# Side work of a projection spread over more units, and VectorE work of a chunk recurrence moved behind masks and into later slots

## The chip, the cores and the metric

The kernel runs on all 8 cores of one Trainium2 chip, each core with its own 32 of 256 tokens in the last part and with the full work of the parts ahead of it. Time is device microseconds (us) of the slowest core. An execution is profiled on its slowest core; for the kernel before that is core 1.

## The reference

The reference applies two transformer blocks to 256 tokens of width 2048. Cut to what matters here:

```python
# first block: mixing, output projection, MLP
x = x + concat([y_a, y_b, y_c]) @ w_out
h = rms_norm(x, mlp_norm)
x = x + square(relu(h @ w_mlp_in)) @ w_mlp_out
# second block: third projection, RWKV-7 both ways, attention
h = rmsnorm(x, norm1_w)
z_rwkv, q, k, v = split(h @ w_in_2)
z = z + mu_prev * (z_before - z) + mu_next * (z_after - z)        # centred shift
r, k, v, wl_f, wl_b, al_f, al_b, gl = split(z)
w_log = -softplus(-(w0 + tanh(wl) @ w2)) - 0.5                     # low-rank decay
a = sigmoid(a0 + al @ a2)                                          # low-rank rate
kk = normalised(k * k_k);  k_dir = k * (1 + (a - 1) * k_a)
def step(state, ...):                                              # per head 64 x 64
    sa = state @ (-kk_t)
    state = state * w_t + sa (x) (kk_t * a_t) + v_t (x) k_t
    return state, state @ r_t
x = x + concat([rwkv(...), attention(q, k, v)]) @ w_out_2
x = x + peer_ffn(rmsnorm(x, norm2_w))                              # expert rows by index
return rmsnorm(x, normf_w)
```

## The kernel before, in words

Activations lie transposed: channels on the partitions, tokens along a row. Each projection is cut into units of 128 output channels. A unit takes 2 weight blocks of 8 x 128 x 128 (8 blocks in `mlp_out`). SyncE loads a block (512 KB) into a ring of four (`wring`); ScalarE writes its upper half as bf16 and VectorE the rest (`split_block`, lines 454 and 806) into a ring of four (`sring`); TensorE multiplies three bf16 products for each 128 x 128 (lines 1440 to 1442) into one of two PSUM banks. VectorE empties the bank (`take_z`, line 1141, in the third projection), and only then may TensorE begin the unit after next (`freed`).

Each engine runs its own list in the order in which it is written. In the third projection (`w_in2`, 24 units) side work is hung on unit numbers: `take_z` on VectorE, `scale_z` on ScalarE, `between` on TensorE, each behind the unit's own work. Among it are:

- `own_inputs` (unit 2): the 34 token columns of this core are picked out of the residual and the norm by masks, for the narrow projection (`narrow`, lines 1593 to 1603). The narrow projection computes own queries, own receptance and own gate from 36 more blocks of 512 KB (`w_narrow`) in a ring of three, a pair of blocks behind each unit from `NARROW_FROM` on.
- `swap_lora` (unit 5), then the tanh on ScalarE (line 587), then `lora_sums` (line 1549) on TensorE behind units 6 to 9. The low-rank weights (`lora`, 3 MB) are requested by ScalarE's queue at the end of the MLP (line 554).
- decay sums, log decays, keys, the norm of the keys, and the products with decays and rates (units 8 to 23). `turn_own` turns the own receptance and gate by matmuls behind the last unit.

Then the recurrence is done in five slots (`ORDER`), each a chunk of 64 tokens in a direction: slots two and four of the program's numbering hold own tokens. `g` counts the slots in the order of the run. For each slot TensorE makes the triangle products (line 1706), transposes (1721, 1729), pair products (1742), the inverse of a triangular matrix in five levels (1749), and the products with the state (1802, 1803, 1812, 1820). VectorE's list for a slot: start of the inverse (line 1249), masks on the pair products (1256, 1257), a level factor for each half and level (1262), copies, and behind the slot the state update: line 1275 twice, then `SP_ + PCM` and, for the second and third, copies under the two masks `swapped` and `unswapped` (lines 1278 to 1287). Pieces of attention and of the own receptance hang on (`g`, level): `shift_own` and `decayed_r` at (0, 0) and (0, 2). GpSimd makes the level masks of the triangles (line 780) and, ahead of level mask 4, the decayed state for the next update, for which it waits for `bd_done`. SyncE loads 32 tiles of 1 MB for the tail; tile 6 goes where the state lay and waits for `bd_done` of the third update.

## Time and profile before

| | us |
|---|---|
| median of 3 runs (1724.96 to 1726.34) | 1725.69 |
| the profiled execution | 1722.88 |
| its span, core 1 | 1721.1 |
| spans of the 8 cores | 1705.3 to 1721.1 |

| engine | busy us of the span | share |
|---|---|---|
| TensorE, matmuls | 1477.4 | 86% |
| TensorE, weight loads | 1219.1 | 71% |
| VectorE | 918.7 | 53% |
| ScalarE | 676.4 | 39% |
| GpSimd | 176.1 | 10% |

The share of a span is a mean over stages. The places that matter are those where TensorE has pauses, and these are read from its rows in order of time: a row with a number in brackets says how long the engine was idle ahead of it and what ended the idle time. "issue" there stands for a start that the profile puts down to nothing. The granted clock of TensorE is a share of 2.4 GHz.

### The profile page before, as it was taken

What the parts mean: (1) busy time and instruction counts of PE and PEld (TensorE: products, weight loads), DVE (VectorE), ACT (ScalarE), POOL (GpSimd) and SP (SyncE); (2) the same over time, 40 slices, a digit from 0 to 9 for tenths busy, and PEclk for the clock granted to TensorE, in tenths of its full rate; (3) what the DMA queues carried; (4) which work ended last, traced back from release to release, by engine and by line L of the source; (5) the groups of instructions that cost most, each with busy time, mean ns of one, the idle gap of its engine ahead of it and who ended that gap; (6) DMA issues with size and microseconds to landing.
All of it is one profiled execution on the core that took longest, in us unless ns stands there. A gap on an engine that the chain in (4) does not pass through costs nothing.

```text
span 1721.1 us, 34166 instructions; the slowest of 8 cores (1705.3 to 1721.1 us)
## 1 busy us (share of the span) xinstructions
PE 1477.4 (86%) x15070; PEld 1219.1 (71%) x15070; DVE 918.7 (53%) x1303; ACT 676.4 (39%) x965; POOL 176.1 (10%) x174
## 2 busy tenths in 40 slices
PE   7999999999999999999999998889978878523223
PEld 6888888888888888788888887666777766100000
DVE  5555786665565655445454556466655422253442
ACT  4444644455555555444444443454433333010000
POOL 0000001210000000000000000000035310032331
PEclk9999999999999999999999999899989898655555
DMA  7765556666666666566666667767630162979997
GB/s 221 245 199 175 172 160 182 200 195 207 199 205 198 203 203 202 177 198 202 203 200 204 198 203 215 241 231 247 200 108 2 53 220 100 339 264 338 343 335 276
DMA packets 85029, 355.65 MB, mean 207 GB/s; under 512 B 9232, under 2 KB 11664, under 8 KB 72336
## 3 DMA queue, kind: packets, MB, share of 16 engines
q1 hardware_dynamic: 71856, 277.40, 52.1%
q0 software_dynamic: 9216, 67.11, 11.3%
q10 hardware_dynamic: 3808, 8.93, 1.7%
q8 instruction: 119, 1.95, 0.4%
q14 instruction: 30, 0.25, 0.1%
HBM read 353.15 MB, written 0.26 MB: 205 GB/s over the span
## 4 chain that ended last, share of the span: by engine, by line
PE 75%; DMA 13%; DVE 6%; issue 2%; ACT 1%; another core or an unknown queue 1%; SPq 0%; POOL 0%; ACTq 0%; POOLq 0%; DVEq 0%
PE ps L1440 20%; PE ps L1441 20%; PE ps L1442 20%; DMA arena<-in_u_tab,arena 5%; PE ps L1749 4%; DMA arena<-in_v_tab,arena 4%; DMA arena<-in_w_narrow 2%; DMA wring<-in_w_tail 1%; DMA wring<-in_w_in 1%; PE ps L1677 1%; DVE arena L1381 1%; PE ps L1438 1%; DVE sring L806 1%; PE ps L1889 1%
## 5 line engine op out<-in xcount | busy, mean ns | idle before, releaser
L806 DVE TENSOR_TENSOR sring<-wring,sring 128x1024 bf16<-128x1024 f32 x418 | 511.5, 1227 | 495.5 <-ACT sring L454 494.9
L454 ACT ACTIVATE sring<-wring 128x1024 bf16<-128x1024 f32 x418 | 439.4, 1054 | 422.4 <-PE ps L1442 402.4
L1440 PE MATMUL ps<-hbuf,sring 128*128 128x256 bf16 x2064 | 565.3, 274 | 10.8 <-DVE aux L1141 9.5
L1441 PE MATMUL ps<-hbuf,sring 128*128 128x256 bf16 x2064 | 564.9, 274 | 0.0
L1442 PE MATMUL ps<-hbuf,sring 128*128 128x256 bf16 x2064 | 564.8, 274 | 0.0
L1440 PE MATMUL ps<-arena,sring 128*128 128x256 bf16 x1280 | 349.6, 273 | 4.0 <-DVE arena L966 4.0
L1441 PE MATMUL ps<-arena,sring 128*128 128x256 bf16 x1280 | 349.5, 273 | 0.0
L1442 PE MATMUL ps<-arena,sring 128*128 128x256 bf16 x1280 | 349.5, 273 | 0.0
L1440 PEld LDWEIGHTS ps<-hbuf,sring 128*128 128x128 bf16 x2064 | 202.7, 98 | 54.5 <-issue 17.9
L1441 PEld LDWEIGHTS ps<-hbuf,sring 128*128 128x128 bf16 x2064 | 202.8, 98 | 24.1
L1442 PEld LDWEIGHTS ps<-hbuf,sring 128*128 128x128 bf16 x2064 | 202.8, 98 | 24.1
L1889 PE MATMUL ps<-arena 128*32 128x512 f32 x256 | 59.8, 1036 | 138.9 <-DMA arena<-in_v_tab,arena 76.3
L1889 PEld LDWEIGHTS ps<-arena 128*32 128x32 f32 x256 | 7.1, 142 | 191.4 <-DVE arena L1385 130.7
L1440 PEld LDWEIGHTS ps<-arena,sring 128*128 128x128 bf16 x1280 | 125.5, 98 | 18.9 <-DVE arena L966 4.3
L1442 PEld LDWEIGHTS ps<-arena,sring 128*128 128x128 bf16 x1280 | 125.5, 98 | 14.8
L1441 PEld LDWEIGHTS ps<-arena,sring 128*128 128x128 bf16 x1280 | 125.5, 98 | 14.7
L1381 DVE CUSTOM_DVE_ANT_0 arena<-arena 128x2048 f32<-128x2048 f32 x32 | 73.3, 2292 | 99.9 <-DMA arena<-in_u_tab,arena 99.4
L1749 PE MATMUL ps<-arena 64*64 64x64 f32 x2400 | 85.1, 230 | 20.4 <-DVE arena L1257 9.7
L1749 PEld LDWEIGHTS ps<-arena 64*64 64x64 f32 x2400 | 80.5, 145 | 29.4 <-issue 18.1
L721 ACT ACTIVATE arena<-arena 128x4 f32<-128x4 f32 x8 | 1.7, 207 | 176.9 <-DVE arena L1381 176.9
L548 ACT ACTIVATE aux<-aux 128x256 f32<-128x256 f32 x64 | 26.7, 417 | 103.4 <-DVE aux L975 103.4
L748 POOL TENSOR_TENSOR aux<-xT 128x256 f32<-128x256 f32 x32 | 24.8, 776 | 379.0 <-DVE xT L836 379.0
(392 smaller groups left out, 1176.4 us busy)
## 6 DMA issues: line engine op xcount, KB each, us to landing
wring<-in_w_in SPq DMA_DIRECT2D x136, 512.0 KB, 4.5
wring<-in_mlp_in SPq DMA_DIRECT2D x128, 512.0 KB, 4.1
wring<-in_mlp_out SPq DMA_DIRECT2D x128, 512.0 KB, 4.2
arena<-in_w_narrow SPq DMA_DIRECT2D x36, 512.0 KB, 6.2
wring<-in_w_out SPq DMA_DIRECT2D x32, 512.0 KB, 4.1
wring<-in_w_tail SPq DMA_DIRECT2D x8, 1024.0 KB, 8.9
hbuf<-in_w_tail SPq DMA_DIRECT2D x8, 1024.0 KB, 12.8
sring<-in_w_tail SPq DMA_DIRECT2D x8, 1024.0 KB, 16.1
```

The lines of the kernel that those rows point to most:

```text
L454: S_.activation(sv[:, n % RING, 0], wv[:, n % RING], ACT.Copy).then_inc(hi_done, 1)
L548: S_.activation(sqr[:, r], rl[:, r], ACT.Square)
L748: G_.tensor_tensor(n_sq[:, r], x3[:, 2 * i + r], x3[:, 2 * i + r], ALU.mult).then_inc(sq_chunk, 1)
L806: V.tensor_tensor(sv[:, n % RING, 1], wv[:, n % RING], sv[:, n % RING, 0], ALU.subtract).then_inc(lo_done, 1)
L1381: V.tensor_tensor_reduce(out=junk, in0=rows[:, e % GATHERS], in1=hb, scale=1.0, scalar=0.0, op0=ALU.mult, op1=ALU.add, accum_out=dots[:, j ...
L1438: ins = mm(out, wv[:, b % RING, k], h32[:, kt], start=first, stop=last)
L1440: mm(out, sv[:, b % RING, 0, k], hi(kt)[:, at], start=first, stop=False)
L1441: mm(out, sv[:, b % RING, 0, k], lo(kt)[:, at], start=False, stop=False)
L1442: ins = mm(out, sv[:, b % RING, 1, k], hi(kt)[:, at], start=False, stop=last)
L1677: ins = mm(ps[TO * q:TO * q + TO, bank, 0:tile.shape[-1]], lhs, tile[:, q], start=first, stop=last)
L1749: ins = mm(out[b:b + HD, (c % 4) * HD:(c % 4 + 1) * HD], lhs[b:b + HD], rhs[b:b + HD], start=True, stop=True)
L1889: ins = mm(ps[TO * q:TO * q + TO, 0, :], gelu_spread[:, j], rows[:, e % GATHERS, 512 * q:512 * q + 512], start=j == 0, stop=j == SLOTS - 1)
```

## The change

It does the following:

- In the MLP: 2 of the 3 MB of low-rank weights are requested by SyncE behind block 64 of `mlp_out`; ScalarE requests the first third at the end of the MLP as before. The buffer lies 1536 words later.
- The narrow projection begins behind unit 6 (5 before); its first three blocks are requested together behind block 15. The turn of the own queries, ScalarE's copies and the second request of constants move by one or two units with it.
- `own_inputs` comes in three parts, at units 2, 3 and 4.
- The norm of the keys comes one unit earlier; the second swap comes in two halves (units 19 and 20); `GG * lw` moves from unit 17 to 18; `B_` moves from unit 23 to 22. TensorE waits for two of the three preparations ahead of the first triangles, and GpSimd too; `turn_own` stands behind the first triangles.
- `shift_own` is cut in two, at (1, 3) and (2, 0), and `decayed_r` goes to (2, 4). Two scalings of (0, 3) go to (0, 4).
- The state update behind slot g is `state_sum` behind the masks of slot g + 1, and `state_kept` ahead of its level 1.

```diff
-NARROW_FROM = 5
+NARROW_FROM = 6
@@ SyncE
-                    if name == "w_in2" and k % 2:
-                        for i in (k - 16, k - 15):
-                            if i >= 0:
-                                load_narrow(i)
-            for i in range(UNITS["w_in2"] * 2 - 15, NARROW):
+                    if name == "mlp_out" and k == 64:
+                        sp.dma_start(words(16896, 4096), A["lora"][:, 2048:6144]).then_inc(lora_in, 16)
+                    if name == "w_in2" and k == 15:
+                        for i in range(NARROW_HELD):
+                            load_narrow(i)
+                    if name == "w_in2" and k % 2 and k >= 21:
+                        load_narrow(k - 18)
+                        load_narrow(k - 17)
+            for i in range(UNITS["w_in2"] * 2 - 17, NARROW):
@@ ScalarE
-            act.dma_start(words(13312, 6144), A["lora"]).then_inc(lora_in, 16)
+            act.dma_start(words(14848, 2048), A["lora"][:, 0:2048]).then_inc(lora_in, 16)
...
@@ VectorE, third projection
-                if u == 2:
-                    own_inputs()
+                if 2 <= u < 5:
+                    own_inputs(u - 2)
...
                 if u == 17:
+                    key_norm_root()
                     summed_keys()
                 if u == 18:
-                    key_norm_root()
+                    key_norm_factor()
+                    grown_keys()
                 if u == 19:
-                    key_norm_factor()
+                    v.wait_ge(z_done, SHIFTED)
+                    swap_chunks(V0, 4)
                 if u == 20:
-                    v.wait_ge(z_done, SHIFTED)
-                    swap_chunks(V0)
+                    key_norm()
+                    swap_chunks(V0 + 4, 4)
                 if u == 21:
-                    key_norm()
                     decayed_keys()
                 if u == 22:
                     rates_times_keys()
-                if u == 23:
                     v.wait_ge(e_ready, 2)
                     V.tensor_tensor(B_, by64(aa), by64(lw), ALU.mult).then_inc(prep_done, 1)
+                if u == 23:
                     v.wait_ge(e_ready, 3)
@@ VectorE, recurrence
-                if (g, l) == (0, 0):
+                if (g, l) == (1, 3):
                     shift_own()
-                if (g, l) == (0, 2):
+                if (g, l) == (2, 0):
+                    shift_own_next()
+                if (g, l) == (2, 4):
                     decayed_r()
...
                     rsqrt(r_y, r_m, r_s, r_y, None)
+                if (g, l) == (0, 4):
                     V.scalar_tensor_tensor(flat(qa), flat(qa), gq8, r_y[:, 0:256], ALU.mult, ALU.mult)
...
+            def state_sum(g):
+                v.wait_ge(dl_used, 2 * g + 2)
+                if g == 0:
+                    V.tensor_tensor(BD, SP_, PCM, ALU.add).then_inc(bd_done, 1)
+                else:
+                    link(V.tensor_tensor(PCM, SP_, PCM, ALU.add))
+
+            def state_kept(g):
+                if g == 1:
+                    V.tensor_scalar(held, PCM, unswapped, None, ALU.mult)
+                    V.tensor_scalar(BD, PCM, swapped, None, ALU.mult).then_inc(bd_done, 1)
+                    v.wait_ge(bd_done, 2)
+                if g == 2:
+                    link(V.scalar_tensor_tensor(BD, PCM, swapped, held, ALU.mult, ALU.add))
+                    V.tensor_scalar(held, PCM, unswapped, None, ALU.mult).then_inc(bd_done, 1)
...
+                if 1 <= g < 4:
+                    state_sum(g - 1)
                 for l in range(5):
+                    if l == 1 and 1 <= g < 4:
+                        state_kept(g - 1)
...
@@ TensorE
-            turn_own()
...
-            pe.wait_ge(prep_done, 3)
-            pe.wait_ge(nar_act, NAR_ACT["window1"])
+            pe.wait_ge(prep_done, 2)
+            pe.wait_ge(nar_act, NAR_ACT["r1_copied"])
+            triangles(ORDER[0])
+            turn_own()
```

Three places in the order of instructions. First VectorE's list in units 2 and 3 of the third projection, before; L806 is the split of a weight block, L1141 empties the bank, the two lines behind it are the centred shift, and the rows from L996 on are `own_inputs`:

```order
L806 TENSOR_TENSOR sring<-wring,sring 128x1024 x2
L1141 TENSOR_TENSOR aux<-ps,aux 128x256
L986 SCALAR_TENSOR_TENSOR arena<-aux,par,arena 128x255
L989 SCALAR_TENSOR_TENSOR arena<-aux,par,arena 128x255
L996 TENSOR_SCALAR arena<-xT,tail_cst 128x16x33
L998 SCALAR_TENSOR_TENSOR arena<-xT,tail_cst,arena 128x16x33 x3
L996 TENSOR_SCALAR arena<-xT,tail_cst 128x16
L998 SCALAR_TENSOR_TENSOR arena<-xT,tail_cst,arena 128x16 x2
L996 TENSOR_SCALAR aux<-aux,tail_cst 128x33
L998 SCALAR_TENSOR_TENSOR aux<-aux,tail_cst 128x33 x3
```

The same place after the change, where L810 is the split and L1156 empties the bank:

```order
L810 TENSOR_TENSOR sring<-wring,sring 128x1024 x2
L1156 TENSOR_TENSOR aux<-ps,aux 128x256
L990 SCALAR_TENSOR_TENSOR arena<-aux,par,arena 128x255
L993 SCALAR_TENSOR_TENSOR arena<-aux,par,arena 128x255
L1017 TENSOR_SCALAR arena<-xT,tail_cst 128x16x33
L1018 SCALAR_TENSOR_TENSOR arena<-xT,tail_cst,arena 128x16x33
L810 TENSOR_TENSOR sring<-wring,sring 128x1024 x2
L1156 TENSOR_TENSOR aux<-ps,aux 128x256
L990 SCALAR_TENSOR_TENSOR arena<-aux,par,arena 128x255
L993 SCALAR_TENSOR_TENSOR arena<-aux,par,arena 128x255
L1020 SCALAR_TENSOR_TENSOR arena<-xT,tail_cst,arena 128x16x33
L1021 SCALAR_TENSOR_TENSOR arena<-xT,tail_cst,arena 128x16x33
```

Two of the wide operations stand behind the splits and the scaling of unit 3; the small ones follow in unit 4.

Second, VectorE's list from the end of the second slot into the third, before; L1275 takes the state sums, L1280 to L1283 are the state update, L1249 starts the inverse, L1257 are the masks, L1262 the level factors:

```order
L1198 TENSOR_TENSOR arena<-ps,xT 128x512
L1275 TENSOR_TENSOR xT<-ps,xT 128x512 x2
L1280 TENSOR_TENSOR xT<-xT 128x1024
L1282 TENSOR_SCALAR arena<-xT,tail_cst 128x1024
L1283 TENSOR_SCALAR xT<-xT,tail_cst 128x1024
L1249 TENSOR_TENSOR arena<-arena 128x512
L1257 TENSOR_TENSOR arena<-ps,xT 64x4x64 x4
L1262 TENSOR_TENSOR arena<-arena,ps 128x256 x4
```

After the change the start is L1287, the masks are L1295, the level factors L1304, and the update is L1266, L1271 and L1272; L1043 and L1044 are the second part of the own receptance:

```order
L1215 TENSOR_TENSOR arena<-ps,xT 128x512
L1317 TENSOR_TENSOR xT<-ps,xT 128x512 x2
L1287 TENSOR_TENSOR arena<-arena 128x512
L1295 TENSOR_TENSOR arena<-ps,xT 64x4x64 x4
L1266 TENSOR_TENSOR xT<-xT 128x1024
L1304 TENSOR_TENSOR arena<-arena,ps 128x256 x2
L1043 TENSOR_TENSOR arena<-xT,arena 128x320
L1044 TENSOR_TENSOR aux<-aux,arena 128x320
L1271 TENSOR_SCALAR arena<-xT,tail_cst 128x1024
L1272 TENSOR_SCALAR xT<-xT,tail_cst 128x1024
L1304 TENSOR_TENSOR arena<-arena,ps 128x256 x2
```

The start and the masks are ahead of all three operations of the update; two of these and two more stand between the level factors.

Third, TensorE's list from the end of the third projection into the first slot, before; L1613 and L1614 turn the own receptance and gate, L1706 are the triangles, L1721 and L1729 transposes, L1742 pair products:

```order
L1442 MATMUL ps<-hbuf,sring 128x256
L1613 MATMUL ps<-cst,xT 128x34 x4
L1614 MATMUL ps<-cst,arena 128x34
L1613 MATMUL ps<-cst,xT 128x34 x4
L1614 MATMUL ps<-cst,arena 128x34
L1706 MATMUL ps<-arena 64x64 x16
L1721 MATMUL ps<-cst,arena 128x128 x4
L1729 MATMUL ps<-cst,arena 128x128 x8
```

After the change, where L1633 are the last narrow blocks, L1735 the triangles, L1643 and L1644 the turn:

```order
L1472 MATMUL ps<-hbuf,sring 128x256
L1633 MATMUL ps<-arena 34x128 x16
L1735 MATMUL ps<-arena 64x64 x16
L1643 MATMUL ps<-cst,xT 128x34 x4
L1644 MATMUL ps<-cst,arena 128x34
L1643 MATMUL ps<-cst,xT 128x34 x4
L1644 MATMUL ps<-cst,arena 128x34
L1750 MATMUL ps<-cst,arena 128x128 x4
```

A pair of narrow blocks has come behind the last unit, and the triangles stand ahead of the turn.

## Rows read from the trace of the kernel before

**Rows 1.** Stretches: us, busy us (instructions) per engine, granted clock, DMA share, GB/s

```profile
820.00:1040.00 220.00, 220.00 (x2017) 197.19 (x2016) 110.21 (x104) 92.88 (x94) 15.12 (x20) 1.00 0.68 201
1078.00:1082.00 4.00, 4.00 (x22) 2.91 (x21) 3.57 (x5) 1.76 (x4) 0.00 (x0) 0.56 0.88 288
1249.00:1260.00 11.00, 9.69 (x144) 9.09 (x144) 5.46 (x10) 3.15 (x6) 8.55 (x8) 0.70 0.97 318
1270.00:1272.00 2.00, 2.00 (x43) 2.00 (x41) 0.00 (x0) 0.98 (x3) 0.00 (x0) 0.50 0.04 8
```

**Rows 2.** DMA issues of the page: count, KB each, us to landing

```profile
wring<-in_mlp_out SPq DMA_DIRECT2D x128, 512.0 KB, 4.2
```

**Rows 3.** TensorE, third projection: start, us, line, operands [idle before, releaser]

```profile
1066.09 0.28 PE L1440 MATMUL ps<-hbuf,sring 128*128 128x256 bf16 x1 [3.06 <-DVE aux L1141]
...
1076.70 0.39 PE L1440 MATMUL ps<-hbuf,sring 128*128 128x256 bf16 x1 [5.20 <-DVE aux L1141]
...
1086.89 1.05 PE L1593 MATMUL ps<-arena 128*32 128x512 f32 x4 [2.42 <-DMA arena<-in_w_narrow]
...
1092.04 1.92 PE L1593 MATMUL ps<-arena 128*32 128x512 f32 x4 [4.10 <-DMA arena<-in_w_narrow]
...
1099.77 3.20 PE L1549 MATMUL ps<-arena 128*128 128x192 f32 x24
...
1250.31 1.98 PE L1706 MATMUL ps<-arena 64*64 64x64 f32 x32 [2.96 <-DVE arena L998]
```

**Rows 4.** ScalarE, third projection: a weight block's upper half, and the tanh

```profile
1061.60 1.06 ACT L454 ACTIVATE sring<-wring 128x1024 bf16<-128x1024 f32 x1 [4.52 <-DMA wring<-in_w_in]
...
1090.30 0.63 ACT L587 ACTIVATE arena<-arena 128x512 f32<-128x512 f32 x1 [1.25 <-DVE arena L1071]
```

**Rows 5.** DMA issues between 1040 and 1064 us

```profile
wring<-in_w_in SPq DMA_DIRECT2D x7, 512.0 KB, 9.5
arena<-in_lora ACTq DMA_DIRECT2D x1, 3072.0 KB, 16.6
```

**Rows 6.** VectorE, third projection, units 2 to 5

```profile
1064.47 1.23 DVE L806 TENSOR_TENSOR sring<-wring,sring 128x1024 bf16<-128x1024 f32 x1 [0.56 <-ACT sring L454]
1065.61 0.42 DVE L1141 TENSOR_TENSOR aux<-ps,aux 128x256 f32<-128x256 f32 x1
...
1066.86 0.49 DVE L996 TENSOR_SCALAR arena<-xT,tail_cst 128x528 f32<-128x528 f32 x1
1067.38 2.38 DVE L998 SCALAR_TENSOR_TENSOR arena<-xT,tail_cst,arena 128x528 f32<-128x528 f32 x3
...
1073.31 0.73 DVE L1018 TENSOR_TENSOR arena<-arena,aux 128x544 f32<-128x544 f32 x1
...
1088.04 0.35 DVE L1066 TENSOR_SCALAR arena<-arena,tail_cst 128x256 f32<-128x256 f32 x1
```

**Rows 7.** TensorE, recurrence, its waits in slot one and at each change of slot

```profile
1268.43 1.86 PE L1749 MATMUL ps<-arena 64*64 64x64 f32 x42 [3.22 <-issue]
...
1282.42 1.57 PE L1749 MATMUL ps<-arena 64*64 64x64 f32 x32 [3.07 <-DVE arena L1262]
...
1295.99 3.42 PE L1749 MATMUL ps<-arena 64*64 64x64 f32 x64 [1.10 <-DVE arena L1257]
...
1331.78 3.68 PE L1749 MATMUL ps<-arena 64*64 64x64 f32 x64 [3.49 <-DVE arena L1257]
...
1368.46 1.12 PE L1749 MATMUL ps<-arena 64*64 64x64 f32 x16 [4.06 <-DVE arena L1257]
```

**Rows 8.** Chain that ended last, state update at two changes of slot: start, us

```profile
1291.97 1.74 DVE xT L1278
...
1363.23 2.18 DVE xT L1286
```

**Rows 9.** VectorE, first operation of `shift_own`

```profile
1260.52 1.32 DVE L1027 TENSOR_TENSOR aux<-arena,par 128x320 f32<-128x320 f32 x1
```

**Rows 10.** VectorE's waits, 1250 to 1440 us: total us, times, longest

```profile
DVE arena L1262 <- PE ps L1749: 62.4, 27, 8.1
```

77 lines of the change are left out of this document (37 added, 40 removed).

## The prediction, made before the changed kernel ran

> **What bounds the kernel now.** I read the busy times by stretch first. Through the last stretch of the MLP TensorE is busy 220.00 of 220 us at full clock [rows 1], so nothing that the change does there can gain; it can only lose. From about 1045 us (third projection, `w_in2`) to 1440 us (the chunk recurrence of the RWKV mixer) it is different: the list of TensorE's idle times [rows 3, 7] shows pauses of 1 to 5 us ahead of the matmuls that wait, and the other stretches of [rows 1] show what comes with them: behind a pause the granted clock stands at 0.5 to 0.6, the lower level (1.2 GHz), for about 4 us. At full clock 2017 matmuls took 220 us, 0.109 us each [rows 1]; between 1078 and 1082 only 22 ran in 4 us. So a pause of 3 us or more costs itself and some 2 us behind it. The change works in just these stages. From about 1450 us on, the output and query tiles and then the expert rows are waited for; the change has no edit there, and I let that tail move with its start.
>
> **The front of the third projection.** A unit is 48 matmuls, 48 x 0.109 = 5.2 us. Unit 3 ended at 1063.0 (1066.09 - 3.06), the first low-rank product behind unit 6 began at 1099.8 [rows 3]. That is 36.8 us for three units (15.7) and one pair of narrow blocks (1.1): 20 us lost, in four pauses (3.06, 5.20, 2.42, 4.10) and two low stretches.
> Their causes: (a) ScalarE waited 4.52 us for a weight block at 1061.60 [rows 4]; in that window a block landed after 9.5 us, beside the 3 MB of low-rank weights that took 16.6 us [rows 5], where 4.2 us is the median in the MLP [rows 2]. (b) VectorE was in `own_inputs` from 1066.86 to 1074.04 [rows 6], 7.2 us in one piece ahead of the split and of the scaling that frees the bank. (c) The first narrow blocks were requested too late, two waits on DMA.
> After the change, walked with the same durations: only 1 MB is left at the start (1 MB at the 288 GB/s of [rows 1] is 3.6 us, against 11 for three), so blocks 8 and 9 are there when ScalarE is free at 1057, and unit 4 starts at 1063 without a wait. `own_inputs` comes as 0.5 + 0.8, 2 x 0.8, and about 4.2 us [rows 6] behind units 2, 3 and 4. VectorE then runs without a break: split of 10 and 11 until 1065.8, bank of unit 3 free at 1066.2 (unit 5 wants it at 1068.1), splits of 12 and 13 until 1071.9, bank of unit 4 at 1072.3 (unit 6 wants it at 1073.4). Both in time, so unit 6 ends at 1078.6. Three narrow blocks are requested near 1066 and are there.
> What is late next: the low-rank products behind unit 6 need the tanh, that needs the swap of the low-rank rows, and VectorE reaches it only after the last part of `own_inputs` (1077.6), two splits of 1.23 each, unit 5's scaling and shift (1.3, from 1065.61 to 1066.86 in [rows 6]): 1081.4. Swap and tanh took 1090.30 + 0.63 - 1088.04 = 2.9 us [rows 4, 6], so the products start near 1084.6, a new pause of 6 us, with a low stretch of 2.4 behind it. Loss in the new order 6.0 + 2.4 = 8.4 against 20: **gain 11.5**. Bounds: without the new pause 20; if blocks still come late, as at 1061, 8.
> From unit 7 to unit 22 nothing gets shorter. Narrow blocks, their requests and their use move by one unit together, and the long VectorE piece behind unit 10 stays, and so do the two waits for a narrow block that follow it. The key norm, one unit earlier, keeps its distance to its partners. I count 0 (bounds -2 to +2). VectorE has two splits, scaling and shift (3.8 us) in each unit; the growth product now shares unit 18 with the norm factor, as it shared unit 17 before.
>
> **The end of the projection.** TensorE waited 2.96 us at 1250.31 [rows 3] for VectorE's last products, and the clock over 1249 to 1260 was 0.70 [rows 1]: with 0.5 as the low level that is a good half of 11 us low, some 2 us of it lost on the path. Now the product with the rates stands behind unit 22, under the 5.2 us of unit 23 and its narrow pair; the picked decays are not waited for by TensorE, and the triangles run while ScalarE copies the gate rows. The transposes of the window hide its copies. **Gain 4.8** (bounds 3 to 5.5).
>
> **The own receptance out of slot one.** VectorE began `shift_own` at 1260.52 [rows 9] and TensorE waited 3.22 us at 1268.43 [rows 7]; that row says "issue", but its start is the end of the first level factor behind `shift_own`. The clock was at 0.50 right after (43 matmuls in 2 us) [rows 1], 1.7 us lost. The two scalings (256 and 512 columns, together some 1.1 us by the 0.73 for 544 columns in [rows 6]) that go behind the last level's factor shorten the 3.07 at 1282.42 [rows 7] by as much. **Gain 6.0**. The moved pieces (1.5 us behind level 3 of slot two, 1.0 behind level 0 of slot three, 0.8 behind its level 4) lie in VectorE's waits on TensorE. If that cover is gone they cost 3.3 together; bounds 2.5 to 6.5.
>
> **State update behind the masks.** The chain of waits runs through one VectorE operation over 1024 columns from slot one to two, and through three such at each of the next two changes of slot, 1.74 and 2.18 us in the two that stand in [rows 8], with the factor start and the masks behind them, and TensorE was idle 1.10, 3.49 and 4.06 [rows 7]. After the change the factor start and the masks follow the state products directly:
> - one to two: TensorE goes on at 1294.9, where its products end; its 64 start products took 3.42 with a low clock, 2.0 to 2.4 are enough: 1.1 + 1.4 = 2.5.
> - two to three: idle 3.49 and 1.7 of the low stretch behind it (its start products took 3.68 for 2.0 to 2.4, and the stretch outlasts them): 5.2.
> - three to four: idle 4.06, 0.3 more inside the masks, and 2.0 of the low stretch: 6.4.
> The moved work: the sum (1.2 alone, 1.75 beside GpSimd) now delays the first level factor by up to 1 us, under TensorE's attention work of 1 to 1.9 us. The two masked copies (about 2 alone, by 0.49 for 528 columns in [rows 6]; 3.5 at the 1.74 of [rows 8]) stand ahead of level 1's factor, where VectorE waits 62.4 / 27 = 2.3 us for each pair of products [rows 10]: 0 to 1.1 of a pause in slot three, I take 0.6. 0.7 more for masks that still come singly. **Gain 14.1 - 1.3 = 12.8**; bounds: 5 (the moved work comes back as waits) and 14.
> Behind it in queues: GpSimd's decay of the state waits for it and must end ahead of level 3, two levels later; SP's request of tiles 6 and 7 waits for the third update, some 10 us later against TensorE. They are needed at level 3 of slot four; 2 MB at 288 GB/s are 7.3 us, under two levels and four output tiles. No cost; up to 5 if that fails.
>
> **Two megabytes in the MLP.** A block period is 24 x 0.109 = 2.62 us. A request leaves four periods less the split (1.06 in [rows 4], 1.23 in [rows 6]) ahead of its need, 8.2 us, and landing takes 4.2 [rows 2]; the converted ring holds 5.4 more: 9 us of cover. 2 MB at 288 GB/s are 7.3 us; at the 201 GB/s of [rows 1] 10.4. I take 0, bound -4 (1.4 and a low stretch). The Trainium skill, "DMA: Bandwidth & Descriptors" (Queues, rings and completion order), says that each DMA engine consumes the descriptors of one ring in order, and shares between rings by turns. By that rule the transfer stands whole ahead of the next block on SP's ring, not beside it as ScalarE's did; the trace of before has no such case on SP's ring. The 7.3 us above take it so; sharing would give less.
>
> **Sum.** 11.5 + 0 + 4.8 + 6.0 + 12.8 + 0 = 35.1 us. The profiled execution took 1722.9 us (span 1721.1 and 1.8 around it): 1687.8. It ran 2.8 under the median of 1725.7, so the median comes to 1690.6.
>
> **Rivals.**
> - The moved state work comes back as waits (the masked copies and GpSimd's decay late at levels 1 and 3) and the clock still falls. For it: only 2.3 us of wait at a level. State gain 5 for 12.8, receptance 4: 1700.
> - The late low-rank part remains or the new pause is longer: front gain 5: 1697.
> - The 2 MB stop TensorE in the MLP, more than once as the ring refills, 8 us: 1699. For it: DMA share 0.68 already. Against: 9 us cover.
> - Slower: VectorE becomes the bound of the third projection. Each unit has 3.8 us of splits, scaling and shift, and side work of 2 to 4 us; if it paced units 4 to 23, all the side work that now lies beside TensorE would come out. It turns slower from 35 / 20 = 1.8 us lost per unit, and at 2.2 gives 1735. Against it: total side work is about 50 us, with 24 x 3.8 = 91 it fits in the 187 us of the stage.
> - The change does not do what it says (a wait I have not seen holds the same places): within 0.2%.
>
> **Numbers.** Forecast 1690.6, chance 0.50 (own range 1685 to 1696); state work back 0.16; front 0.14; MLP 0.09; slower 0.02; no change 0.02; more gain than the sum (no new pause at the tanh) 0.07, 1682. 0.2% (3.5 us) is what a measurement can tell. Range 1683 to 1703. Faster 0.96, same 0.02, slower 0.02.
>
> **What would show it.** Right: no TensorE wait at unit 4 and 5, one of about 6 us ahead of the first low-rank product; no wait ahead of the triangles; none of 3 us in level 1 of slot one; no waits on masks over 1 us; the clock near 1.0 from 1290 on. Wrong: a pause in the MLP; VectorE waited for at levels 0 and 1; tile 6 waited for.

## The result and the profile after

The changed kernel took 1696.66 us (median of three runs, 1696.06 to 1698.01) against 1725.33 for the kernel before on the same chip: ratio 0.9838, 95% interval [0.9819, 0.9858]. That is 28.7 us less by the medians, where 35.1 were forecast. The profiled execution took 1696.06 us. A fourth execution took 1867.79 us with the cores of one die at a lower granted clock; most kernels here have such slow executions too, and they are left out of all times, ratios and profiles below.

The spans of the cores, after (us from the first to the last instruction, and TensorE's mean granted clock):

```profile
core 1: 1688.1 us, clock 0.915
core 4: 1678.5 us, clock 0.921
core 7: 1694.2 us, clock 0.916
```

Core 1, the slowest before (1721.1), became 33.0 us faster, and core 7 (1694.2) now ends last. Since another core sets the end, I read means over the eight cores: 1715.5 before, 1687.2 after, 28.3 less, about the whole result. The table holds such means, worked out from the first or last instruction of the same lines on every core. Front: last residual addition of the MLP to the first low-rank product. Middle: to the start of VectorE's emptying of the bank of unit 23. End: to the first product of the inverse. Recurrence: to the last one. Tail: the rest of the span. Each ratio is to the kernel before on the same chip.

| kernel | ratio, interval | front | middle | end | recurrence | tail |
|---|---|---|---|---|---|---|
| before | 1 | 55.5 | 145.7 | 11.7 | 173.9 | 286.1 |
| changed | 0.9838 [0.9819, 0.9858] | 40.3 | 150.0 | 9.2 | 159.0 | 285.7 |
| changed_again | 0.9838 [0.9818, 0.9858] | 40.3 | 151.4 | 10.2 | 159.2 | 288.5 |
| undo_state | 0.9897 [0.9882, 0.9912] | 40.3 | 151.1 | 9.9 | 168.3 | 289.5 |
| undo_own | 0.9866 [0.9851, 0.9881] | 40.3 | 152.5 | 9.2 | 163.9 | 291.6 |
| undo_inputs | 0.9873 [0.9833, 0.9913] | 42.6 | 147.5 | 9.1 | 160.0 | 290.5 |
| undo_lora | 0.9857 [0.9839, 0.9875] | 44.8 | 151.3 | 10.8 | 158.4 | 287.2 |
| swap_early | 0.9844 [0.9829, 0.9859] | 41.4 | 152.3 | 10.0 | 158.3 | 289.2 |
| narrow_pool | 0.9785 [0.9757, 0.9813] | 40.3 | 140.0 | 9.5 | 158.7 | 288.7 |
| tiles_spread | 0.9849 [0.9833, 0.9865] | 40.3 | 149.5 | 9.3 | 158.0 | 288.7 |
| tanh_early | 0.9813 [0.9800, 0.9826] | 36.1 | 150.1 | 10.0 | 158.9 | 290.0 |
| decay_late | 0.9828 [0.9811, 0.9845] | 40.3 | 150.7 | 9.4 | 157.1 | 289.7 |
| tiles_held | 0.9829 [0.9816, 0.9841] | 40.3 | 151.5 | 9.4 | 150.6 | 298.8 |
| best | 0.9720 [0.9708, 0.9733] | 36.1 | 138.9 | 9.3 | 155.7 | 289.6 |

The tail differs by up to 6 us among kernels that do the same there, so I take it, as an estimate, that a total resolves some 3 us and a stage (front, recurrence) about 1; between the two profiles of the changed kernel the middle differs by 1.4. The "end" of the changed kernels holds 1.94 us of narrow blocks that stood earlier before.

The stretches that answer to [rows 1], after, core 1 (us, busy us and instructions of TensorE, weight loads, VectorE, ScalarE, GpSimd, then clock, DMA share, GB/s):

```profile
820.00:1040.00 220.00, 220.00 (x2017) 197.19 (x2016) 110.12 (x105) 92.65 (x94) 15.14 (x20) 1.00 0.70 211
1249.00:1260.00 11.00, 10.09 (x277) 8.87 (x272) 3.82 (x9) 6.31 (x14) 3.05 (x3) 1.00 0.27 108
```

The MLP runs as before with two more megabytes fetched, and the clock around the first product of the inverse is 1.00, where 1249 to 1260 before held the wait and the low level.

TensorE's pauses in the third projection and the first slot, which answer to [rows 3] and the first of [rows 7] (in brackets: idle time ahead, and what ended it):

```profile
1083.50 6.20 PE L1579 MATMUL ps<-arena 128*128 128x192 f32 x24 [4.09 <-ACT arena L591]
1146.42 1.92 PE L1623 MATMUL ps<-arena 128*32 128x512 f32 x4 [4.87 <-DMA arena<-in_w_narrow]
1163.63 1.05 PE L1626 MATMUL ps<-arena 128*34 128x512 f32 x4 [1.39 <-DMA arena<-in_w_narrow]
1197.86 1.05 PE L1626 MATMUL ps<-arena 128*34 128x512 f32 x4 [1.66 <-DMA arena<-in_w_narrow]
1249.95 0.67 PE L1653 MATMUL ps<-arena,cst 128*128 128x256 f32 x2 [0.46 <-ACT arena L638]
1263.28 1.86 PE L1780 MATMUL ps<-arena 64*64 64x64 f32 x32 [2.02 <-DVE arena L1304]
```

Gone are the pauses at units 4 and 5, the 2.96 ahead of the triangles and the 3.22 in level 1 of slot one. New is the pause at the tanh (L591), on every core alike, and the larger pauses for narrow blocks.

In slots two to five:

```profile
1287.60 1.93 PE L1668 MATMUL ps<-arena 64*32 64x256 f32 x32 [1.92 <-DVE arena L1244]
1340.10 1.85 PE L1780 MATMUL ps<-arena 64*64 64x64 f32 x48 [0.75 <-DVE arena L1295]
1360.97 1.07 PE L1706 MATMUL ps<-arena 128*32 128x512 f32 x8 [2.21 <-issue]
1376.47 0.90 PE L1735 MATMUL ps<-arena 64*64 64x64 f32 x12 [3.02 <-issue]
```

The waits of 3.49 and 4.06 us on masks [rows 7] have become 0.75 at most. A new one of 1.92 stands behind the rope products of slot two.

The recurrence slot by slot, from VectorE's copy behind each slot, means over the cores in us:

| kernel | slot 1 | 2 | 3 | 4 | 5 |
|---|---|---|---|---|---|
| before | 31.0 | 33.0 | 35.9 | 49.3 | 28.1 |
| changed | 24.4 | 33.3 | 30.3 | 43.4 | 31.0 |
| changed_again | 24.5 | 33.3 | 30.4 | 44.4 | 30.0 |
| undo_state | 25.2 | 33.0 | 35.6 | 50.6 | 27.4 |
| undo_own | 28.9 | 33.5 | 30.3 | 45.5 | 29.1 |
| decay_late | 25.2 | 30.9 | 30.3 | 44.1 | 30.1 |
| tiles_held | 25.0 | 33.5 | 30.4 | 37.9 | 27.5 |

Against the forecast's 18.8 us for the recurrence it gained 14.9: slot two gained nothing and slot five lost 2.9. The middle of the projection lost 4.3. These are the places to explain.

### The profile page after: what moved, and what is told of

Same layout as the page of the kernel before. It is cut to its first block, busy times and chain, and to the rows that moved or that the text cites. A ratio compares the mean times of both kernels' runs of the same rounds, so it can differ in the third digit from the quotient of the medians.

```text
span 1694.2 us, 34175 instructions; the slowest of 8 cores (1678.5 to 1694.2 us)
## 1 busy us (share of the span) xinstructions
PE 1470.9 (87%) x15070; PEld 1214.3 (72%) x15070; DVE 916.0 (54%) x1307; ACT 675.3 (40%) x965; POOL 177.6 (10%) x174
## 4 chain that ended last, share of the span: by engine, by line
PE 78%; DMA 12%; DVE 5%; issue 2%; ACT 1%; another core or an unknown queue 1%; POOL 0%; SPq 0%; ACTq 0%; POOLq 0%; DVEq 0%
PE ps L1470 21%; PE ps L1471 21%; PE ps L1472 21%; DMA arena<-in_u_tab,arena 5%; PE ps L1780 4%; DMA arena<-in_v_tab,arena 4%; DMA wring<-in_w_tail 1%; DVE arena L1411 1%; PE ps L1706 1%; DMA arena<-in_w_narrow 1%; PE ps L1468 1%; PE ps L1579 1%; PE ps L1920 1%; DVE sring L810 1%
## 5 line engine op out<-in xcount | busy, mean ns | idle before, releaser
L810 DVE TENSOR_TENSOR sring<-wring,sring 128x1024 bf16<-128x1024 f32 x418 | 511.3, 1227 | 483.6 <-ACT sring L458 483.0
L1472 PEld LDWEIGHTS ps<-arena,sring 128*128 128x128 bf16 x1280 | 125.7, 98 | 14.9
L1780 PEld LDWEIGHTS ps<-arena 64*64 64x64 f32 x2400 | 76.0, 137 | 16.6 <-issue 12.5
L1780 PE MATMUL ps<-arena 64*64 64x64 f32 x2400 | 81.1, 222 | 7.6 <-issue 2.6
```

The lines of the kernel that those rows point to most:

```text
L810: V.tensor_tensor(sv[:, n % RING, 1], wv[:, n % RING], sv[:, n % RING, 0], ALU.subtract).then_inc(lo_done, 1)
L1472: ins = mm(out, sv[:, b % RING, 1, k], hi(kt)[:, at], start=False, stop=last)
L1780: ins = mm(out[b:b + HD, (c % 4) * HD:(c % 4 + 1) * HD], lhs[b:b + HD], rhs[b:b + HD], start=True, stop=True)
```

## Experiments

Each is the changed kernel with one edit; differences are to the means of the two runs of the changed kernel.

**undo_state**

```diff
-                if 1 <= g < 4:
-                    state_sum(g - 1)
-                    if l == 1 and 1 <= g < 4:
-                        state_kept(g - 1)
...
                         V.tensor_tensor(PCM[:, 4 * j:4 * j + 4], ps[:, 2 + j, :].rearrange("p (c t) -> p c t", t=P), PCM[:, 4 * j:4 * j + 4], ALU.mult).then_inc(dl_used, 1)
+                    state_sum(g)
+                    state_kept(g)
```

> The changed kernel with the state update back behind the state products, ahead of the factor start and the masks; all other parts stay. Theory 1 (the forecast's term, 12.8 us, is right and the 7 missing us lie in the third projection): 12 to 14 us slower than the changed kernel, 1709 to 1711. Theory 2 (the term was oversized: the trace of the changed kernel shows slot two gaining 0.9 of 2.5 us, and slot five losing 2.5 to 5 us again on waits named issue): 8 to 10 us slower, 1705 to 1707; on the mean of the cores the stretch from the first level product to the end of the inverse is longer by as much.

The recurrence was 9.2 us longer, the ratio 0.0059 higher (10.2 us). TensorE waited for the masks at each change of slot again:

```profile
1276.46 3.63 PE L1778 MATMUL ps<-arena 64*64 64x64 f32 x64 [1.11 <-DVE arena L1295]
1312.15 3.14 PE L1778 MATMUL ps<-arena 64*64 64x64 f32 x54 [3.48 <-DVE arena L1295]
1348.63 1.12 PE L1778 MATMUL ps<-arena 64*64 64x64 f32 x16 [3.94 <-DVE arena L1295]
```

By slots the part gives 5.2 in slot three and 6.7 in slot four, costs 3.1 in slot five, and gives nothing in slot two. Theory 2 stands; the two losses, in slots two and five, get a run each below.

**undo_own**

```diff
-                if (g, l) == (1, 3):
+                if (g, l) == (0, 0):
                     shift_own()
-                if (g, l) == (2, 0):
+                if (g, l) == (0, 0):
                     shift_own_next()
-                if (g, l) == (2, 4):
+                if (g, l) == (0, 2):
                     decayed_r()
...
                     rsqrt(r_y, r_m, r_s, r_y, None)
-                if (g, l) == (0, 4):
```

> The changed kernel with the own receptance (shift, scaling by the decays, scaling of q and k) back in slot one, its scratch tile back at its old place. Theory 1 (forecast's 6.0): 6 us slower, 1703, with TensorE's 3 us waits behind level 1 and level 4 of slot one back. Theory 2 (slot one gained 5.4 but the three pieces cost in slots two and three what the trace shows as the 1.9 us wait behind the rope products): only 3.5 to 4.5 us slower, and the 1.9 us wait of slot two is gone.

The recurrence was 4.8 us longer, and the ratio says the same, 0.0028. Slot one shows its pauses again:

```profile
1257.57 10.62 PE L1779 MATMUL ps<-arena 64*64 64x64 f32 x288 [2.58 <-issue]
1271.26 1.15 PE L1779 MATMUL ps<-arena 64*64 64x64 f32 x32 [3.07 <-DVE arena L1303]
```

Neither theory was right: the size is between them, and the wait of slot two stayed (1.92 here too, slot two 33.5). So the moved receptance is not its cause.

Much of what the receptance takes in slot one goes with GpSimd working beside it. One of its operations on VectorE in the kernel before, GpSimd's second operation of the decay there, the same VectorE operation in undo_own, and its new place in slot two of the changed kernel:

```profile
1261.77 2.64 DVE L1028 TENSOR_TENSOR aux<-arena,c 128x320 f32<-128x320 f32 x1
1261.58 2.49 POOL L775 TENSOR_TENSOR xT<-xT 128x1024 f32<-128x1024 f32 x1
1250.90 2.65 DVE L1039 TENSOR_TENSOR aux<-arena,c 128x320 f32<-128x320 f32 x1
1293.26 0.48 DVE L1039 TENSOR_TENSOR aux<-arena,c 128x320 f32<-128x320 f32 x1
```

Its five operations of this shape take 7.3 us together in the kernel before, 6.7 in undo_own and 2.4 in the changed kernel, where GpSimd is idle at both new places. That these 4.3 us are most of the 4.8 that undoing the edit cost is argued: no run has the receptance in slot one with GpSimd kept away.

**undo_inputs and undo_lora**: the two causes of the old front, one at a time.

```diff
-                if 2 <= u < 5:
-                    own_inputs(u - 2)
+                if u == 2:
+                    for part in range(3):
+                        own_inputs(part)
```

> The changed kernel with own_inputs in one piece of 7 us behind unit 2 again; only 1 MB of low-rank weights is still fetched at the start of the projection. Theory 1 (the one piece was what held units 4 and 5): 5 to 7 us slower than the changed kernel, with a 4 to 5 us wait of TensorE near 1074 back; since the low-rank swap is then reached with less ahead of it, the pause at the tanh shrinks and gives back up to 3 us. Theory 2 (the weight blocks that landed late did most): 0 to 2 us slower.

```diff
-                    if name == "mlp_out" and k == 64:
-                        sp.dma_start(words(16896, 4096), A["lora"][:, 2048:6144]).then_inc(lora_in, 16)
...
             act.dma_start(words(14848, 2048), A["lora"][:, 0:2048]).then_inc(lora_in, 16)
+            act.dma_start(words(16896, 4096), A["lora"][:, 2048:6144]).then_inc(lora_in, 16)
```

> The changed kernel with all 3 MB of the low-rank weights fetched by ScalarE's queue at the end of the MLP, none during it. Theory 1 (blocks 8 and 9 land late beside 3 MB): TensorE waits about 3 us at unit 4 near 1063, and the time is 3 to 5 us longer, 1700 to 1702. Theory 2 (the pause at the tanh swallows the wait, since VectorE is what is late there): the projection's front is under 1 us longer at the first low-rank product and the time within 1 us.

TensorE's pauses in undo_inputs, core 1:

```profile
1074.17 0.28 PE L1471 MATMUL ps<-hbuf,sring 128*128 128x256 bf16 x1 [3.16 <-DVE aux L1156]
1087.87 3.27 PE L1580 MATMUL ps<-arena 128*128 128x192 f32 x24 [1.38 <-ACT arena L591]
```

and in undo_lora:

```profile
1070.37 0.28 PE L1469 MATMUL ps<-hbuf,sring 128*128 128x256 bf16 x1 [2.44 <-DVE aux L1155]
1092.22 6.21 PE L1578 MATMUL ps<-arena 128*128 128x192 f32 x24 [5.96 <-ACT arena L590]
```

With own_inputs in one piece the wait behind it is back (3.16), but the pause at the tanh shrinks by 2.7 and the 24 low-rank products run in 3.27 instead of 6.20 us: front 2.3 longer, middle 3.2 shorter, end of the inverse at 1402.4 against 1402.8. So the three parts are worth 2.3 us in the front, and the longer pause at the tanh takes them back behind it. The total does not settle it: its ratio is 0.0035 higher (6 us), in an interval of 0.004 to each side, and 3.4 us of that lie in the tail. With 3 MB at the start the front is 4.5 longer and the inverse ends 6.0 later (the ratio says 3.3, with the tail's spread in it). Here the pause at the tanh swallowed nothing: late blocks delay ScalarE and VectorE, and the pause got longer as well. Of the two, the low-rank transfer is the part that paid. The third cause named in the forecast, the late start of the narrow blocks, has no run of its own.

**changed_again** is the changed kernel unedited, the base for the next three.

> The changed kernel itself, unedited, as the base for the three kernels beside it. Expected: the ratio of before, 0.984 within 0.002, and on the mean of the cores the first low-rank product at 1083 us, the end of the inverse at 1401 to 1403. Were the mean end of the inverse off by more than 2 us, differences of that size in the other runs could not be read.

The ratio came out the same, the end of the inverse 2.6 us later (1404.1), more than the 2 us set as the limit; 1.4 of it lies in the middle, where the waits for narrow blocks (of 0.3 us and more) were 8.2 us on the mean of the cores instead of 7.5. So I compare stages, and take the mean of the two runs for the changed kernel.

**narrow_pool**: the 36 requests leave SyncE's row.

```diff
-                    if name == "w_in2" and k == 15:
-                        for i in range(NARROW_HELD):
-                            load_narrow(i)
-                    if name == "w_in2" and k % 2 and k >= 21:
-                        load_narrow(k - 18)
-                        load_narrow(k - 17)
...
             squares(2, "mlp_out")
+            for i in range(NARROW):
+                if i == 0:
+                    pool.wait_ge(blk_mm, BLOCK0["w_in2"] + 9)
+                if i >= NARROW_HELD:
+                    pool.wait_ge(nar_mm, i - NARROW_HELD + 1)
+                G_.dma_start(narrow_ring[i % NARROW_HELD], A["w_narrow"][i]).then_inc(nar_in[i % NARROW_HELD], 16)
```

> The changed kernel with the 36 requests of narrow blocks issued by GpSimd, which is idle there, instead of standing in SyncE's row behind requests of weight blocks that wait for a split; each waits for nothing but its place in the ring of three. Theory 1 (the waits of 4.9 to 5.8, 1.4 to 2.3 and 1 to 1.7 us for narrow blocks come from that row, held by VectorE's long piece behind unit 10): they go, with the low clock behind them, and the middle (150.0 us on the mean of the cores) becomes 141 to 144, the time 5 to 8 us shorter. Theory 2 (a ring of three requests too late whoever issues, landing takes 6.4 us): small waits in many units, the middle within 2 us of 150 or longer.

Middle 140.0 instead of 150.7, ratio 0.0053 lower (9 us, with an interval of 0.0028 to each side). The waits for narrow blocks fell from 7.5 to 8.2 us to 0.64 on the mean of the cores. The other 3.5 us I put down to the low stretches behind them: from 1146 to 1152 us core 1 stood at a clock of 0.60 in the changed kernel and at 1.00 here. What held the requests is seen in SyncE's row of the changed kernel (DMA issues; the number behind the start is how long a row of issues lasted):

```profile
1128.09 0.33 SPq L420 DMA_DIRECT2D wring<-in_w_in  x1
1128.46 0.90 SPq L411 DMA_DIRECT2D arena<-in_w_narrow  x2
1137.61 1.50 SPq L420 DMA_DIRECT2D wring<-in_w_in  x2
1139.15 0.90 SPq L411 DMA_DIRECT2D arena<-in_w_narrow  x2
```

Almost ten us pass between two narrow pairs, because the block requests ahead of them wait for splits, and VectorE has its long piece behind unit 10 ahead of these:

```profile
1133.62 2.83 DVE L1104 TENSOR_TENSOR arena<-arena 128x2560 f32<-128x2560 f32 x1
1136.36 2.35 DVE L810 TENSOR_TENSOR sring<-wring,sring 128x1024 bf16<-128x1024 f32 x2
```

The block request of 1137.61 leaves when the first of these splits is done, and the narrow pair of 1139.15 behind it is the one TensorE waits for until 1146.42. From issue to landing a narrow block took 6.4 us from SyncE and 6.3 from GpSimd (7.3 in best, below). The Trainium skill, "SBUF — State Buffer" (SBUF: two separate sides), warns that a DMA issued from GpSimd can starve while VectorE runs an operation that locks GpSimd out of the port pair that the two share; the 6.3 us show no such cost for these 36.

**swap_early and tanh_early**: the pause at the tanh.

```diff
+                if u == 4:
+                    v.wait_ge(z_done, K0)
+                    swap_lora()
                 if 2 <= u < 5:
                     own_inputs(u - 2)
...
-                if u == 5:
-                    v.wait_ge(z_done, K0)
-                    swap_lora()
```

and for tanh_early also, on ScalarE:

```diff
+                if u == 5:
+                    act.wait_ge(swap_done, 1)
+                    S_.activation(pT2[:, WL:WL + 2], pT2[:, WL:WL + 2], ACT.Tanh).then_inc(lin_ready, 1)
                 if u < SHIFTED:
                     act.wait_ge(freed, UNIT0["w_in2"] + u + 1)
...
-                if u == 5:
-                    act.wait_ge(swap_done, 1)
-                    S_.activation(pT2[:, WL:WL + 2], pT2[:, WL:WL + 2], ACT.Tanh).then_inc(lin_ready, 1)
```

> The changed kernel with the swap of the low-rank rows behind unit 4, ahead of the last part of own_inputs, instead of behind unit 5. Theory 1 (the pause of 4.1 us at the tanh and the low clock behind it, 3.0, were a plain loss of the new order): both go, the first low-rank product starts 4 us earlier and the time is 5 to 7 us under the changed kernel, ratio near 0.980. Theory 2 (the units that follow are held by VectorE's work and by the narrow blocks, which are no earlier): the middle of the projection gets longer by most of it, and 0 to 2 us are left.

> As swap_early (the swap of the low-rank rows behind unit 4), and ScalarE takes the tanh ahead of its scaling of unit 5 instead of behind it. Theory 1 (in swap_early the swap ended at 1076.3, but the tanh stood behind a scaling that waited 6.6 us for VectorE, so the place in ScalarE's row is what counts): the tanh ends near 1078.5, the first low-rank product follows unit 6 without the pause of 4.1 us and at full clock, 1079 to 1081 instead of 1083.3 on the mean of the cores; 24 low-rank products take 3.2 instead of 6.2 us. With the middle as in the changed kernel the time is 4 to 7 us shorter, ratio 0.980. Theory 2 (what is won in front of them is waited for again at the narrow blocks, whose requests stand behind splits held by VectorE): the waits for narrow blocks grow by as much, 0 to 2 us are left.

swap_early failed, for a reason in neither theory. The last operation of the swap on VectorE:

```profile
1075.91 0.35 DVE L1084 SCALAR_TENSOR_TENSOR arena<-arena,tail_cst 128x128 f32<-128x128 f32 x1
```

and ScalarE's row behind it:

```profile
1083.05 0.51 ACT L576 ACTIVATE arena<-aux,c 128x256 f32<-128x256 f32 x1 [6.61 <-DVE aux L1156]
1083.58 1.28 ACT L591 ACT_TABLE_LOAD   x1
1084.87 0.63 ACT L591 ACTIVATE arena<-arena 128x512 f32<-128x512 f32 x1
```

The swap was ready at 1076.3, but the tanh stands behind the scaling of unit 5, which waits 6.61 us for VectorE. With the tanh ahead of that scaling, ScalarE's row:

```profile
1076.94 1.28 ACT L576 ACT_TABLE_LOAD   x1
1078.23 0.63 ACT L576 ACTIVATE arena<-arena 128x512 f32<-128x512 f32 x1
```

and on TensorE, behind unit 6:

```profile
1080.84 3.20 PE L1579 MATMUL ps<-arena 128*128 128x192 f32 x24
```

No pause, 24 products in 3.20 us, front 4.2 shorter. Of the 3.0 us of low clock saved, though, only 0.6 is left at the end of the middle: its waits for narrow blocks rose to 8.8 us on the mean of the cores. Ratio 0.9813 against 0.9838, 4.3 us; both theories hold in part.

**decay_late**: the wait of slot two. GpSimd's decay of the state moves from ahead of its fifth level factor to behind the sixth, and waits for a product of the third level.

```diff
-                        if slot not in OWN_SLOTS:
+                        if slot not in OWN_SLOTS and g != 1:
...
+                    if (g, l) == (1, 5):
+                        pool.wait_ge(bd_done, 1)
+                        pool.wait_ge(x_ready, 16)
+                        G_.tensor_tensor(PCM, PC[:, :, slot].unsqueeze(2).to_broadcast([P, 8, P]), blockones.unsqueeze(1).to_broadcast([P, 8, P]), ALU.mult).then_inc(pcm_done, 1)
+                        pool.wait_ge(pcm_done, 2)
+                        G_.tensor_tensor(SP_, BD, PCM, ALU.mult).then_inc(sp_done, 1)
+                        pool.wait_ge(sp_done, 2)
```

> The changed kernel with GpSimd's decay of the state in slot two (two operations over 1024 columns) moved from ahead of the fifth level factor to behind the third level's first products, so that it no longer runs beside VectorE's rope products. Theory 1 (the 1.9 us wait of slot two is the price of GpSimd and VectorE running side by side): the rope products take 0.42 and 0.69 instead of 0.93 and 1.75 us, the wait falls to 0.3 to 0.5, the recurrence of 159.1 us is 1.2 to 1.6 shorter. Theory 2 (VectorE reaches the rope products late for another reason, the state sum ahead of level 0 and the state work that follows): the wait stays above 1.2, or comes back behind level 3 or 4, where GpSimd now runs beside the softmax: 0 on the recurrence.

The rope products of slot two on VectorE in the changed kernel:

```profile
1282.94 0.93 DVE L1238 TENSOR_TENSOR aux<-arena 128x256 f32<-128x256 f32 x1
1283.79 1.75 DVE L1239 TENSOR_TENSOR aux<-arena 128x512 f32<-128x512 f32 x1
```

GpSimd beside them, the second operation of the decay and two level factors:

```profile
1279.89 2.35 POOL L779 TENSOR_TENSOR xT<-xT 128x1024 f32<-128x1024 f32 x1
1282.32 2.68 POOL L784 TENSOR_TENSOR arena<-arena,xT 128x512 f32<-128x512 f32 x2
```

The same products in decay_late:

```profile
1280.45 0.42 DVE L1245 TENSOR_TENSOR aux<-arena 128x256 f32<-128x256 f32 x1
1280.78 0.69 DVE L1246 TENSOR_TENSOR aux<-arena 128x512 f32<-128x512 f32 x1
```

and TensorE's wait for them:

```profile
1283.52 1.93 PE L1675 MATMUL ps<-arena 64*32 64x256 f32 x32 [0.33 <-DVE arena L1251]
```

Theory 1: slot two 2.4 us shorter (33.3 to 30.9), the recurrence 2.0; the total (0.9828 against 0.9838) is too coarse to show it. In undo_state, where the sum of the state ends earlier, the two products take 0.42 and 0.69 us as well. In the changed kernel the two level factors behind the decay run into the rope products, and an operation of 0.69 us takes 1.75. By the Trainium skill, "SBUF — State Buffer" (SBUF: two separate sides), the port pair of VectorE and GpSimd is an exclusive lock held for a whole instruction; the trace shows the price, 0.51 and 1.06 us in the two operations that meet GpSimd's, but with the ends of single GpSimd operations only roughly known it does not tell a lock from a share.

**tiles_spread and tiles_held**: the waits named issue.

```diff
                     sp.wait_ge(tile_mm, p - TILES_HELD + 1)
+                    if p < 16:
+                        sp.wait_ge(x_ready, (32, 34, 36, 38, 40, 43, 46, 49)[p - 8])
```

and, in the other, `if p == TILES_HELD: sp.wait_ge(x_ready, 50)`.

> The changed kernel with the requests of tiles 8 to 15 spread over slots four and five (each also waits for a level's first product, some 6 us apart), where they all come within 16 us and keep the DMA engines at 0.97 to 1.02 from 1350 to 1380 us. Theory 1 (TensorE's waits named issue in slots four and five, 2.2 + 1.0 + 3.0 us on core 1, are its own instructions coming late through full DMA engines): they shrink to under 1 us each, the clock there goes from 0.80 to 1.0, and the recurrence of 159.0 us becomes 151 to 154, the time 4 to 7 us shorter. Theory 2 (those waits belong to branches or other work and not to the DMA): no change in them, 0 or some us slower if a tile comes late at the output product near 1412.

> The changed kernel with the requests of tiles 8 to 15 (8 MB) held until the last level of slot five, so that in the recurrence only tiles 6 and 7 and the gate weights are fetched. Theory 1 (TensorE's waits named issue follow the DMA load, as in the run with spread tiles, where they moved with the requests): the wait of 3 to 4 us ahead of the triangles behind slot four is gone, and with it most of the 3.9 near 1365; the recurrence of 159.1 us becomes 152 to 155. The output product near 1426 then waits for its tiles: 8 MB at 330 GB/s are 25 us from 1402, so the first ones are there and the last come late by 0 to 8 us, and the whole is within 4 us of the changed kernel. Theory 2 (those waits do not depend on tiles 8 to 15): the recurrence stays within 1 us of 159.

The load in the changed kernel, core 1, by the DMA share (last but one column):

```profile
1340.00:1350.00 10.00, 9.88 (x226) 6.74 (x228) 5.88 (x10) 2.58 (x7) 1.74 (x2) 1.00 0.26 88
1360.00:1370.00 10.00, 7.38 (x149) 6.19 (x151) 0.84 (x2) 2.79 (x7) 0.00 (x0) 0.83 1.02 348
1370.00:1380.00 10.00, 6.99 (x174) 6.72 (x171) 1.38 (x2) 1.36 (x3) 1.75 (x2) 0.80 0.99 348
```

In tiles_held:

```profile
1360.00:1370.00 10.00, 7.38 (x206) 6.25 (x208) 0.84 (x2) 3.25 (x9) 0.00 (x0) 1.00 0.01 3
1370.00:1380.00 10.00, 9.22 (x216) 8.67 (x216) 6.14 (x12) 3.56 (x7) 6.64 (x5) 1.00 0.01 3
```

In tiles_spread the wait ahead of the triangles behind slot four (3.84 in the run beside it) is gone, and another came up in slot five:

```profile
1364.70 1.07 PE L1708 MATMUL ps<-arena 128*32 128x512 f32 x8 [3.86 <-issue]
1400.61 4.79 PE L1782 MATMUL ps<-arena 64*64 64x64 f32 x100 [3.30 <-issue]
```

with SyncE's request of tile 14:

```profile
1393.15 0.33 SPq L449 DMA_DIRECT2D xT<-in_w_tail  x1
```

So the waits follow the load, but spreading it as I did only moves them (8.1 us in slots four and five on the mean of the cores, against 8.1 and 8.3 in the two runs of the changed kernel, counting waits of 0.3 us and more). Held back, the tiles leave the recurrence 8.5 us shorter (150.6), 6.0 in slot four and 3.0 in slot five: 2.9 us of these waits are left, some 5.3 fewer, and the rest I put down to the clock and smaller gaps. All of it is given back: the output product then waits for its tiles and the tail is longer by 11.7 us than the mean of the two runs. The total is unchanged within its interval. That TensorE's own instructions come late through full DMA engines is argued from this; the profile shows a queue named instruction, but not which fetch was late.

**best**: narrow_pool, tanh_early and decay_late together.

> The changed kernel with three edits together: narrow blocks requested by GpSimd, swap and tanh early, decay of slot two late. If the parts add (narrow blocks 10 to 11 us on the mean of the cores as measured, tanh 4 to 7, decay 1.2 to 1.6): middle 138 to 141, front 37 to 38, recurrence 157.5; the time 15 to 18 us under the changed kernel, ratio 0.974 to 0.976. If the early low-rank products only run into narrow blocks that a ring of three cannot deliver sooner: 10 to 12 us, ratio 0.977.

1681.96 us, median of five runs (1679.62 to 1683.6), beside 1728.56 for the kernel before: ratio 0.9720 [0.9708, 0.9733], 20 us under the changed kernel, more than the 15 to 18 expected. All pauses over 0.4 us of core 1 from 1055 us to the end of slot one:

```profile
1143.28 1.05 PE L1621 MATMUL ps<-arena 128*32 128x512 f32 x4 [2.08 <-DMA arena<-in_w_narrow]
1235.43 0.67 PE L1651 MATMUL ps<-arena,cst 128*128 128x256 f32 x2 [0.47 <-ACT arena L623]
1248.24 1.15 PE L1778 MATMUL ps<-arena 64*64 64x64 f32 x32 [1.99 <-DVE arena L1302]
```

Front 4.2, middle 11.8 and recurrence 3.4 shorter than in the changed kernel, 19.4 together, where the three edits alone gave 10.7, 4.8 and 2.0 in these stages. Of the 1.9 us beyond that sum 0.5 lie in the middle and 1.4 in the recurrence, about what separates two profiles of one kernel; no cause is shown for them.

## Why the prediction was right, and where it was not

- **The number.** 1696.66 lies within the range of 1683 to 1703, but 6.1 us above the forecast and just outside its own narrower range of 1685 to 1696; the rival "front gain 5: 1697" stands closer to it, and the profile excludes that rival (the front gained all that was forecast). What speaks for the account are the stages, not the total.
- **Front.** The first low-rank product came at 1083.50 on core 1 (forecast 1084.6), with no wait at units 4 and 5, a pause of 4.09 us where 6.0 were worked out, and a low stretch of 3.0 (2.4). The sum holds. Of its causes, (a), the late blocks, was worth 4.5 us in the front by undo_lora, where the forecast's bounds (11.5 and 8) leave 3.5 for it, and (b), the one piece of own_inputs, 2.3 in the front with 3.2 given back in the middle. Of the other 8.4 of the 15.2 us, 1.1 is the narrow pair that left the front; the rest no run takes apart: the later start of the narrow blocks, (c), was not undone, nor were two causes together.
- **Units 7 to 22, "I count 0": the step that failed, outside its bounds.** With its low stretch behind the tanh the forecast has the middle some 2 us longer; it was 4.3 longer, 5.7 in the second run. "The two waits for a narrow block that follow it" did not stay: on the mean of the cores such waits in the middle rose from 6.6 to 7.5 and 8.2 us (over the whole projection they fell from 12.1, because the ones in the front are gone). Requests, blocks and use did move together, but TensorE, less delayed in front, came sooner to blocks whose request VectorE's piece behind unit 10 still held (that this is why they grew is argued). I had read these waits as a fixed thing between two moved lists; narrow_pool shows them to be one row of requests, and worth 10.7 us.
- **End.** Forecast 4.8. The stage was 2.5 us shorter in the first run and 1.5 in the second, with 1.94 us of narrow blocks more in it: 4.4 and 3.4. In its bounds.
- **Own receptance.** Forecast 6.0; slot one became 6.6 shorter, and undoing the edit alone cost 4.8. The forecast counted the pause that this work caused, but did not name what made the work so long: its five operations took 7.3 us beside GpSimd and 2.4 away from it. The other 2.1 us of slot one (28.9 in undo_own, 31.0 before) no run takes apart.
- **State update, forecast 12.8.** 9.2 by undo_state. Two to three: 5.2 forecast, 5.2 measured. Three to four: 6.4 and 6.7. One to two: 2.5 forecast, 0 measured. The wait on the masks did go, but the sum of the state now ends later, so GpSimd's decay and its level factors run into the rope products; decay_late gives 2.4 back. The prediction priced GpSimd beside the sum (1.2 alone, 1.75 beside it), but its decay only as a due time, not as an engine beside VectorE's other work. And slot five, "No cost; up to 5 if that fails" for tiles 6 and 7: the cost was 3.1, not by a late tile but because the load of tiles 6 to 15, which before lay from 1367 to some 1408 and ended with slot four (1407.6, core 1), now lasts to some 1382 where slot five begins at 1372.9. On the mean of the cores slot five has 2.1 us of waits named issue, and 0.2 in undo_state. In tiles_held slot five takes 27.5, as without the edit (27.4 in undo_state).
- **Two megabytes in the MLP.** 0 forecast, 0 measured. The transfer, requested at 858.10, took 11.7 us, the weight block requested next, at 859.88, landed after 11.8 (median 4.2), 1.9 us behind it, and TensorE did not stop: 9 us of cover held against 7.6 more. That the next block stands behind the whole transfer is what the rule of the Trainium skill's "DMA: Bandwidth & Descriptors" (Queues, rings and completion order) said, and this trace agrees.
- **The clock.** "Near 1.0 from 1290 on" held on core 1 from 1290 to 1360 and not beside the tiles: 0.83 and 0.80 from 1360 to 1380.
- **Sum.** Some 7 us were missed. On the means of the cores it is some 2.4 in the middle, 3.9 in the recurrence and 0.4 at the end of the projection, and nothing in front (15.2 forecast, 15.2 measured). Which core ends last changed, but matters little: core 7 now stands 6.9 us above the mean, core 1 stood 5.6 above it.

Of the rivals, "state work back as waits" named the right part for a reason that the trace excludes: on no core does TensorE wait 0.3 us or more for a level factor in slots three and four.

## What to carry to other kernels

A wait for a transfer is a statement on the request, so look at what stands ahead of the request in its row of issues: 36 requests moved to an idle engine were worth 10.7 us, more than any edit of the change that was undone alone. When a step is moved earlier on one engine, look up the row of the engine that uses it: the swap alone gave nothing, the swap with the tanh 4.3 us. When two stages draw on the same slack, price them together: own_inputs in parts and the pause at the tanh were one quantity, and undoing the one gave back the other. Before pricing an operation of VectorE by its length in a trace, look at what GpSimd does beside it: the same operation took 2.64 us in one place and 0.48 in another.

## What the runs showed of the hardware

- TensorE's waits named issue follow the load on the DMA engines. At a share of 0.97 to 1.02 they were mostly 1 to 4 us each, 8.1 us in slots four and five on the mean of the cores; with 8 MB held out of these slots 2.9 remained, and the clock from 1370 to 1380 rose from 0.80 to 1.00.
- A VectorE operation of 128x512 with both inputs in SBUF took 1.75 us beside GpSimd and 0.69 without, one of 128x320 2.64 and 0.48.
- 512 KB requested by GpSimd landed in 6.3 us in narrow_pool and 7.3 in best, by SyncE in 6.4 in the changed kernel.
- All eight cores reached the first low-rank product within 1.3 us of each other after the change (1.9 in changed_again), within 10.5 before (1091.6 to 1102.1).
